# Weights and rows of the next stage loaded early, and a tile's threshold search kept in one round

**Profile.** How to read it: one execution, slowest core, us unless ns; L and a number is a source line. 1 busy time by engine, 2 the same in 40 slices (tenths; PEclk the granted TensorE clock), 3 DMA queues, 4 the chain that set the end, 5 groups by cost and what they waited for, 6 DMA issues and landing times.

```text
span 2669.6 us, 41950 instructions; the slowest of 8 cores (2632.3 to 2669.6 us)
## 1 busy us (share of the span) xinstructions
PE 2036.6 (76%) x13107; PEld 998.9 (37%) x13107; DVE 1004.6 (38%) x1852; ACT 931.3 (35%) x1562; POOL 901.5 (34%) x1499
## 2 busy tenths in 40 slices
PE   1999999980448888535677888888755199999996
PEld 1544444430224444311233334544322054544443
DVE  0312532250224444316677664245532131253224
ACT  1222411120124444315576675356643032141111
POOL 1101531061225556515444433134453300153015
PEclk9999999995779999855678786565566599999998
DMA  9676478438985658370101123711011445634402
GB/s 172 98 118 97 140 150 145 80 126 147 137 164 152 157 152 151 92 146 21 41 31 42 35 58 91 142 43 41 31 44 40 130 87 100 123 100 110 80 16 95
DMA packets 215809, 261.89 MB, mean 98 GB/s; under 512 B 121701, under 2 KB 150122, under 8 KB 214314
## 3 DMA queue, kind: packets, MB, share of 16 engines
q0 software_dynamic: 55424, 115.11, 27.6%
q1 hardware_dynamic: 160170, 144.10, 18.0%
HBM read 301.11 MB, written 77.07 MB: 142 GB/s over the span
## 4 chain that ended last, share of the span: by engine, by line
PE 51%; POOL 10%; issue 10%; DVE 8%; DMA 6%; ACT 6%; SPq 5%; another core or an unknown queue 2%; POOLq 0%; DVEq 0%; ACTq 0%
PE p_pA L575 12%; PE p_pB L581 12%; PE p_pY L615 7%; PE p_Gb L812 5%; PE p_P L1528 3%; PE p_P L1464 2%; PE p_P L1466 2%; DMA s_BIG<-w_condP 2%; SPq L765 2%; ACT s_JA L1554 2%; POOL s_XO L349 1%; PE p_Yc L1405 1%; ACT s_E L1561 1%; POOL s_Tc L1755 1%
## 5 line engine op out<-in xcount | busy, mean ns | idle before, releaser
L575 PE MATMUL p_pA<-s_BIG 128*128 128x512 bf16 (+1 forms) x1760 | 369.1, 353 | 16.7 <-ACT s_S L426 7.6
L581 PE MATMUL p_pB<-s_BIG 128*128 128x512 bf16 (+1 forms) x1760 | 363.4, 350 | 0.0
L495 DVE TENSOR_TENSOR s_H<-s_S,p_pB 128x512 bf16<-128x512 f32 (+1 forms) x220 | 133.5, 608 | 541.0 <-PE p_pB L581 531.0
L615 PE MATMUL p_pY<-s_WD,s_H 128*128 128x512 bf16 x1496 | 326.1, 379 | 5.3 <-DVE s_H L495 4.2
L426 ACT ACTIVATE s_S<-p_pA 128x512 f32<-128x512 f32 (+1 forms) x220 | 117.2, 534 | 525.2 <-PE p_pA L575 525.2
L1628 DVE TENSOR_SCALAR_CACHE_REDUCE s_JD<-s_I,s_BS 128x256 bf16<-128x256 f32 (+14 forms) x270 | 235.8, 873 | 167.3 <-POOL s_BS L1727 158.5
L812 PE MATMUL p_Gb<-s_WI,s_XMb 128*128 128x512 bf16 (+1 forms) x1224 | 269.4, 368 | 3.6 <-DVE s_XMb L982 2.9
L1554 ACT ACTIVATE s_JA<-s_I,s_BS 128x256 bf16<-128x256 f32 (+14 forms) x270 | 222.1, 822 | 133.7 <-POOL s_BS L1727 90.1
L1561 ACT ACTIVATE s_E<-p_P 128x1024 bf16<-128x1024 f32 x153 | 155.8, 1018 | 229.3 <-PE p_P L1466 157.8
L575 PEld LDWEIGHTS p_pA<-s_BIG 128*128 128x128 bf16 x1760 | 159.0, 99 | 186.4 <-issue 30.8
L581 PEld LDWEIGHTS p_pB<-s_BIG 128*128 128x128 bf16 x1760 | 160.6, 99 | 170.6 <-issue 7.8
(11 more groups left out here) (197 smaller groups left out, 2687.9 us busy)
## 6 DMA issues: line engine op xcount, KB each, us to landing
s_BIG<-f1gu POOLq DMA_DIRECT2D x44, 512.0 KB, 7.0
s_BIG<-f2gu POOLq DMA_DIRECT2D x44, 512.0 KB, 6.2
s_BIG<-w_condP POOLq DMA_DIRECT2D x36, 512.0 KB, 8.9
ct_scratch<-s_PO SPq DMA_DIRECT2D x40, 256.0 KB, 2.6
s_XR<-xin SPq DMA_DIRECT2D x17, 512.0 KB, 6.0
xs_scratch<-s_XO SPq DMA_DIRECT2D x17, 512.0 KB, 3.9
s_TAB<-k_rtab SPq DMA_DIRECT2D x17, 512.0 KB, 5.9
s_XRc<-xs_scratch SPq DMA_DIRECT2D x17, 512.0 KB, 3.7
```

Of the source, the lines that this page charges most:

```text
L495: e.tensor_tensor(out=H[:, st[2], s0:s0 + sn], in0=S[m % 2][:, 0:sn], in1=pB[m % 2][:, 0:sn], op=ALU.mult).then_inc(*hit(s + "_h", m))
L575: ins = e.matmul(pA[m % 2][:, 0:sn], lhsT=w[:, 0, kc, :], rhs=xmT[:, kc, s0:s0 + sn], start=(kc == 0), stop=(kc == 7))
L581: ins = e.matmul(pB[m % 2][:, 0:sn], lhsT=w[:, 1, kc, :], rhs=xmT[:, kc, s0:s0 + sn], start=(kc == 0), stop=(kc == 7))
L615: ins = e.matmul(pY[half][:, :], lhsT=H[:, f, l0:l0 + 128], rhs=WD[:, f, half * 512:(half + 1) * 512], start=(f == 0), stop=(f == NFC - 1))
```

**Starting point.**

- time before, median of 3 runs: 2679.2 us (2677.66 to 2682.34)
- profiled execution: its own time / span of its slowest core: 2670.86 / 2669.6 us
- spans of the 8 cores: 2632.3 to 2669.6 us
- TensorE busy with matmuls: 2036.6 us, 76%
- VectorE / ScalarE / GpSimd busy: 1004.6 / 931.3 / 901.5 us
- bytes moved by the DMA engines: 261.89 MB, mean 98 GB/s
- stage seams, by TensorE's first work of the next stage: 682.8, 1135.5 and 2135.3 us

**Task.**

```python
def encoder_layer(x, c, ..., past):
    mod = silu(c) @ w_cond + b_cond            # nine rows of 1024 per sequence: shifts, scales, gates
    x = post_norm(x, swiglu(modulate(x, sh1, sc1), f1_gate, f1_up, f1_down), 1.0 + gt1, 0.5, ln1_g, ln1_b)
    z = modulate(x, sh2, sc2) @ w_in           # 4168 columns: retention q,k,v,gate | attention q,k,v | indexer
    # retention: chunks of 64, per-head norm, swish gate
    # attention: index_score = sum_h iw[h] * relu(iq[h] @ ik.T / 8); top_k 256 of it, softmax over those keys
    x = post_norm(x, [o_ret, o_att] @ w_out, 1.0 + gt2, 1.0, ln2_g, ln2_b)
    x = post_norm(x, swiglu(modulate(x, sh3, sc3), f2_gate, f2_up, f2_down), 1.0 + gt3, 0.5, ln3_g, ln3_b)
# post_norm(x, out, gate, w, g, b) = layer_norm(2**0.25 * x + w * gate * out, g, b)
# d_model 1024, d_ff 2816, 8 attention heads of 64, 8 indexer heads of 64, 4 retention heads of 128
```

**Patch.** Feed-forward 1 leaves five of the nine pieces of w_in on their way into the tile `BIG`, which now outlives the stage, once its second block no longer reads it. Stage 2 loads its first rows ahead of its constants, and issues its copy of the cached values in sixteen parts spread over the tiles, where it was four at the start. The indexer keys stay in SBUF from stage 2 to 3, and the first two tiles' indexer queries and diagonals are made at the end of stage 2. The gate rows of stages 3 and 4 are written to memory in stage 1 and read back as broadcasts, in place of small matmuls and copies. Feed-forward 2 reads its first nine row tiles (bf16 already) through SyncE's queue ahead of all else. All 18 bisection steps of a tile are in round r+1, and the tile is attended in round r+2, so stage 3 has 20 rounds where it had 21. The diff, cut to its core:

```diff
@@ -170,14 +170,17 @@
-def fence(c):
+def fence(c, keep=()):
     tk = c.tk
+    names = [name for name in tk.sems if name not in keep]
     for e in (c.nc.tensor, c.nc.scalar, c.nc.vector, c.nc.gpsimd, c.nc.sync):
-        for name in tk.sems:
+        for name in names:
             if tk.count[name] > 0:
                 e.wait_ge(*tk.own(name))
-    tk.retire(list(tk.sems))
+    tk.retire(names)
@@ -213,7 +216,7 @@
         if f == 9:
-            o += [("m", 2), ("rows",)] if which == 1 else [("rows",)]
+            o += [("m", 2), ("rows",)] if which == 1 else []
     for i in range(9):
@@ -228,7 +231,7 @@
     if which == 1:
-        o.append(("m", 5))
+        o += [("m", 5), ("gr", 0), ("gr", 1)]
     o += [("d", 9 + i) for i in range(8)]
@@ -241,6 +244,14 @@
     return items
+def gate_rows(c, e, GB, i, name):
+    hit = c.tk.hit
+    e.dma_start(out=GB[:, 0, :], in_=c.GR[i][0:1, :].partition_broadcast(128)).then_inc(*hit(name, 0, 16))
+    for b in range(4):
+        e.dma_start(out=GB[32 * b:32 * b + 32, 1, :], in_=c.GR[i][1 + b:2 + b, :].partition_broadcast(32)).then_inc(*hit(name, 1 + b, 16))
...
@@ -298,6 +310,9 @@
         def sp(e):
+            if which == 2:
+                for t in range(9):
+                    e.dma_start(out=H[:, 13 + t, 0:1024], in_=x_bf[t * 128:(t + 1) * 128, :]).then_inc(*hit(s + "_xb%d" % ((t > 0) + (t > 3)), t, 16))
             if which == 1:
@@ -308,7 +323,13 @@
             e.dma_start(out=LNB[:], in_=A[lnb].partition_broadcast(128)).then_inc(*hit(s + "_lnb", 0, 16))
+            if which == 2:
+                gate_rows(c, e, GB, 1, s + "_gb")
             for st in order:
+                if st[0] == "gr":
+                    i = st[1]
+                    e.wait_ge(*at(s + "_gq", (i, 1)))
+                    e.dma_start(out=c.GR[i], in_=GROW[i][0:5, :]).then_inc(*hit(s + "_gst", i, 16))
                 if st[0] == "d":
@@ -356,12 +377,12 @@
                 nxt += 1
-            for t in range(4):
+            for t in range(4 if which == 1 else 0):
                 xload(e, t, H[:, 13 + t, 0:1024])
...
                 nxt += 1
-            for t in range(4, 9):
+            for t in range(4, 9 if which == 1 else 4):
                 xload(e, t, H[:, 13 + t, 0:1024])
@@ -382,6 +403,10 @@
                     xload(e, t, XB[t % 3][:])
+                if st[0] == "d" and st[1] == 9 and which == 1:
+                    e.wait_ge(*at(s + "_b", (1, NFC - 1, 1)))
+                    for g in range(5):
+                        e.dma_start(out=c.BIG[:, g * 4096:(g + 1) * 4096], in_=A["w_inP"][g]).then_inc(*hit("sw_w%d" % g, 0, 16))
                 if st[0] == "d":
...
@@ -581,6 +617,13 @@
                     ins.then_inc(*hit(s + "_b", st[1:]))
+                elif k == "gr":
+                    e.wait_ge(*at(s + "_mod", 5))
+                    for half in range(2):
+                        e.wait_ge(*(at(s + "_ye", (8, half)) if st[1] == 0 else at(s + "_gq", (0, half))))
+                        for q in range(4):
+                            ins = e.transpose(pY[half][0:5, q * 128:(q + 1) * 128], c.MODT[:, (5 + 3 * st[1]) * 8 + half * 4 + q, :], c.identf[:])
+                        ins.then_inc(*hit(s + "_gg", (st[1], half)))
                 elif k == "rows":
...
@@ -621,7 +669,7 @@
         pool(nc.gpsimd)
-        fence(c)
+        fence(c, keep=["sw_w%d" % g for g in range(5)] if which == 1 else ())
@@ -665,6 +713,21 @@
+def first_queries(c, e, r):
+    hit, t = c.tk.hit, TILES[r]
+    e.wait_ge(*c.tk.at("b_as%d" % (t % 2), t))
+    e.wait_ge(*c.tk.at("b_iw%d" % (t % 2), t))
+    e.dma_start(out=c.iqT[r][:].rearrange("p a b -> p (a b)"), in_=c.ATS[t][:, 1024:1536]).then_inc(*hit("c_iq%d" % r, ("q", r), 16))
+    e.dma_start(out=c.IW[r][:], in_=c.IWS[t]).then_inc(*hit("c_iq%d" % r, r, 16))
+def first_diagonal(c, e, r):
+    e.wait_ge(*c.tk.at("c_iq%d" % r, r))
+    e.tensor_tensor(out=c.DIAG[r][:], in0=over(c.identb[:], 1, [128, 8, 128]), in1=over(c.IW[r][:], 2, [128, 8, 128]),
+                    op=ALU.mult).then_inc(*c.tk.hit("c_diag", r))
 def second_stage(c):
@@ -672,7 +735,8 @@
         ps = lambda name, shape, dt=F32: c.ps(es, name, shape, dt)
-        WI = [sb("WI%d" % g, [128, 8, n], BF16) for g, n in enumerate(G_N)]
+        WI = [c.BIG[:, g * 4096:(g + 1) * 4096].rearrange("p (k n) -> p k n", k=8) for g in range(5)]
+        WI += [sb("WI%d" % g, [128, 8, G_N[g]], BF16)[:] for g in range(5, 9)]
         LC = sb("LC", [128, 2, 8])
...
@@ -739,12 +803,12 @@
         def sp(e):
+            load(e, 0)
             for i, (dst, src) in enumerate(((LC, "lnc1"), (GC, "gc"), (CMASK, "cmask"), (ACOS, "acos"), (ASIN, "asin"))):
...
                 e.dma_start(out=S0[b][:], in_=A["sret"][b].rearrange("h k v -> k h v")).then_inc(*hit("b_s0", b, 16))
-            for t in range(2):
-                load(e, t)
+            load(e, 1)
             for st in order:
@@ -771,6 +835,8 @@
                     e.dma_start(out=c.CTS[u], in_=PO[u % 2][:].rearrange("p a b -> p (a b)")).then_inc(*hit("b_ps%d" % (u % 2), u, 16))
+            for r in range(2):
+                first_queries(c, e, r)
             e.wait_ge(*at("b_s32", 15))
...
@@ -1050,15 +1117,13 @@
         def pool(e):
-            for g, n in enumerate(G_N):
-                e.dma_start(out=WI[g][:].rearrange("p k n -> p (k n)"), in_=A["w_inS"] if g == 7 else A["w_inP"][g if g < 7 else 7]).then_inc(*hit("sw_w%d" % g, 0, 16))
-                if g in (3, 6, 8):
-                    pload(e, (3, 6, 8).index(g))
+            for g in range(5, 9):
+                e.dma_start(out=WI[g].rearrange("p k n -> p (k n)"), in_=A["w_inS"] if g == 7 else A["w_inP"][g if g < 7 else 7]).then_inc(*hit("sw_w%d" % g, 0, 16))
+                if g > 5:
+                    pload(e, g - 6)
             e.wait_ge(*at("b_s0", 3))
...
                 e.tensor_copy(out=S0b[b][:], in_=S0[b][:]).then_inc(*hit("b_s0b", b))
-            for b in range(4):
-                e.dma_start(out=c.CVS[b], in_=A["cv"][b]).then_inc(*hit("sw_cv", b, 16))
             for st in order:
@@ -1109,6 +1174,11 @@
                     pload(e, st[1] + 3)
+                if k == "p" and st[1] % 2 == 0 and 2 <= st[1] < 34:
+                    b, q = (st[1] - 2) // 8, (st[1] - 2) // 2 % 4
+                    e.dma_start(out=c.CVS[b][q * 512:(q + 1) * 512, :], in_=A["cv"][b][q * 512:(q + 1) * 512, :]).then_inc(*hit("sw_cv", (b, q), 16))
+            for r in range(2):
+                first_diagonal(c, e, r)
@@ -1119,7 +1189,7 @@
         pool(nc.gpsimd)
-        fence(c)
+        fence(c, keep=("c_iq0", "c_iq1", "c_diag"))
@@ -1161,10 +1231,10 @@
     rank = {t: i for i, t in enumerate(TILES)}
-    att = [[] for _ in range(NT + 4)]
+    att = [[] for _ in range(NT + 3)]
     due = []
     for g, (t, n) in enumerate(units):
-        r = rank[t] + 3
+        r = rank[t] + 2
         att[r].append(("Q", g))
@@ -1186,17 +1256,14 @@
     order = []
-    for r in range(NT + 4):
+    for r in range(NT + 3):
         streams = []
...
             t = TILES[r - 1]
-            streams.append([("b0", t)] + ([("bk", t, k) for k in range(9)] if t >= 2 else []))
-        if 0 <= r - 2 < NT:
-            t = TILES[r - 2]
-            streams.append(([("bk", t, k) for k in range(9, NIT)] if t >= 2 else []) + [("b9", t)])
+            streams.append([("b0", t)] + ([("bk", t, k) for k in range(NIT)] if t >= 2 else []) + [("b9", t)])
         streams.append(att[r])
...
@@ -1286,21 +1349,18 @@
                 e.wait_ge(*at(*readers[n - 2]))
-            elif n < 2:
-                e.wait_ge(*at("c_gb", 2 + n))
             return P[n % 2]
...
             e.dma_start(out=POW2[:], in_=A["pow2"]).then_inc(*hit("c_p2", 0, 16))
-            e.dma_start(out=LNG[:], in_=A["ln2g"].partition_broadcast(128)).then_inc(*hit("c_lng", 0, 16))
-            e.dma_start(out=LNB[:], in_=A["ln2b"].partition_broadcast(128)).then_inc(*hit("c_lnb", 0, 16))
-            e.dma_start(out=IKT[:], in_=c.ATS[:, :, 1536:1664].rearrange("t p n -> p t n")).then_inc(*hit("c_ikt", 0, 16))
-            iload(e, 0)
-            iload(e, 1)
             for t in range(NT):
...
                 e.dma_start(out=V[:, t, :, 0:64], in_=c.VTS[t].rearrange("p (h d) -> p h d", d=64)).then_inc(*hit("c_kt%d" % (t // 4), ("v", t), 16))
+                if t == 3:
+                    gate_rows(c, e, GB, 0, "c_gb")
+                    e.dma_start(out=LNG[:], in_=A["ln2g"].partition_broadcast(128)).then_inc(*hit("c_lng", 0, 16))
+                    e.dma_start(out=LNB[:], in_=A["ln2b"].partition_broadcast(128)).then_inc(*hit("c_lnb", 0, 16))
             ikload(e, 0)
...
@@ -1452,7 +1502,9 @@
                             e.wait_ge(*at("c_nb4", 0))
-                            for i in range(5):
+                        for i in range(t // 4 + 1):
+                            if i not in loaded:
+                                loaded.add(i)
```

(64 more changed lines are left out.)

**Estimate beforehand.** TensorE was taken to bound both feed-forward stages, the change acting on its idle time at three seams and in light rounds of stage 3. -65 - 15 - 22 + 27 = -75 gave 2604 us, between 2560 and 2645 in 8 cases of 10.

**Effect.** Change in run time: +4.0%.

The changed kernel takes 2791.22 us (median of 4 runs) against 2680.77 us: a ratio of 1.0398, interval 1.0362 to 1.0434. It is 4% slower. Ratios here leave out runs that another state of the chip disturbed; the medians beside them do not. The profiled execution's slowest core spans 2788.3 us, 118.7 us more than before.

The account below looks back on a forecast made before the run.

Parts of the forecast that it names:

- the search: Stage 3: 18 bisection steps in a row cost +72 and +10 us, less what the dropped round saves; net +27 us.
- heavy rounds can hide this behind matmuls: Stage 3: rounds with much matmul work cover the 18 serial steps (at least 41 us); the lightest three at either end can't.
- the six lightest rounds: Stage 3, three rounds at either end: the serial steps cost some 12 us more each, +72 us.
- blocking elsewhere: Stage 3, outside the lightest three rounds at either end: the serial steps cost +10 us.
- strongest case for the other side: Serial steps pace all fifteen searched rounds, giving back over 100 us, and stage 2 starves: about 2700 us; slower 0.04.
- the spread copy: Stage 2: copying the cached values across tiles, at a DMA share already 0.59, gives back 15 us of the saving.
- A round less: Stage 3: the round that goes saves about 40 us at the end and 15 us at the start.
- The first seam: Feed-forward 1 into stage 2: TensorE's waits of 89.96 and 22.02 us shrink by 80, 15 given back; net -65 us.
- The second seam: Stage 2 into stage 3: the third tile's queries held TensorE 19.44 us; key loads stay ahead of it; -15 us.
- The third seam: Stage 3 into feed-forward 2: of 44.31 us idle before the first transpose, early row loads and no gate matmuls save 22.

**Why the prediction was wrong.**

The forecast was 2604 us, 75 us faster; the kernel took 2791.22, 110 us slower. The sign failed on one term, the search: a net loss of 27 us had been forecast for it, and stage 3 grew by 191.

**The main cause.** A tile's 18 bisection steps are a chain: two counts, three GpSimd instructions, the next counts. Put into one round with nothing of a second tile between them, every step holds up ScalarE and VectorE, and TensorE behind them. With only the order of stage 3 changed the kernel took 2865.43 us against 2676.4, and stage 3 was 184 us longer. With the chain loosened so that each count uses the threshold of one step earlier (which picks other keys, but takes not one instruction less), the changed kernel took 2616.13 us instead of 2791.22. VectorE's idle time ahead of its counts went 167.3 us before, 415.7 after, 159.8 loosened.

**The step that failed: "heavy rounds can hide this behind matmuls".** The prediction had the cost right where nothing overlaps (2.27 us a step, 41 us for 18) and charged it to the six lightest rounds at 12 us each, for a net +27 us with what a shorter pipeline saves. A round in fact grew by 14.8 us in the mean of fourteen: the three lightest at either end by 102 us together, for 72 forecast, and the eight between them by 105, for 10 forecast as blocking elsewhere. A heavy round does have more matmul time than the chain is long: one of 75.7 us has TensorE busy for 57.7, and 18 of its steps, at 2.81 us each with the longer counts, are 50.6. But each engine takes its work in one fixed order. When ScalarE's next instruction is a count whose threshold is 1.67 us away, or 8.85 us away because a layer norm stands between, the exponentials and score copies behind that count wait too, and TensorE waits for the PSUM buffers that those would free: ahead of the score matmuls it waited 60.9 us for VectorE's copies, where it had been 28.8. What is lost so is added to the round. The page of the Trainium skill "PSUM — Partial Sum Buffer", section "Engine vs sequencer instructions", says that the queues of ScalarE, VectorE and GpSimd are strictly first in, first out; these traces agree: ScalarE's next exponential starts only right behind the count that waited 8.85 us (at 1456.66 us, the one before it at 1444.83), and loosening the wait of the counts alone, with all else in its place, took 168 us out of stage 3 (1157.9 to 990.0).

**The prediction's strongest case for the other side named the mechanism.** It said that the single chain would set the pace of all fifteen searched rounds and give back over 100 us, for about 2700 us; a slower kernel was given a chance of 0.04. The loss came in all rounds as it said and was about twice as large. Its other half did not happen: the spread copy of the cached values did not starve stage 2, whose window of 200 us kept its 170 us of TensorE at a DMA share of 0.84 instead of 0.59.

**A round less was counted as a saving, of 55 us, and the closer pairing that comes with it was a cost.** With the search in one round but the attention still three rounds behind the scores the kernel took 2816.68 us; with the attention two rounds behind and a round less it took 2865.43, with stage 3 40 us longer (1150.6 against 1110.2). In the second the mask is ready only as the search ends, and the attention needs it at once: TensorE waited 71.2 us for masks, and in the first not at all. That this wait makes up the 40 us is read from the traces, not tried by itself. In the changed kernel the part of stage 3 behind the last search's bound became 21 us shorter, where 40 had been forecast, and the part before the first one 6 us longer, where 15 had been forecast as saved.

**The first seam was right in size.** -65 us net was forecast. The trace shows +23.4 in feed-forward 1 and -92.4 in stage 2, so -69. The terms were not, so that the sum fits is in part luck. Of the two waits that the prediction named, 89.96 and 22.02 us, 68 us went where 80 had been forecast. Another 18 us came from a wait of 22.11 us between them that it had not named. The loss of 15 us forecast for the spread copy does not show, and the 23 us in feed-forward 1, put at nothing, came with the early load. The loads of w_in ran beside the down projections, a residual's load came 17 us late, and TensorE waited 12.88 us in turn; the rest of the 23 us is not shown to be theirs (VectorE's timeline after):

```profile
561.46 1.23 DVE L544 SCALAR_TENSOR_TENSOR s_T<-s_XR,s_T 128x1024 f32<-128x1024 f32 x1 [17.03 <-DMA s_XR<-xin]
```

**The second seam gave nothing of its 15 us.** The load of indexer keys and the gate matmuls went, and the first tile started 14 us after the last transposes of stage 2 where it had been 32. But the third tile's queries are still issued behind seventeen pairs of key and value loads, to which gate and norm rows were added, and it began 67.3 us after those transposes where it had been 62.7.

**The third seam and the gate rows gave 3.7 us of 22.** The rows came early, and TensorE's wait for the first of them fell from 44.31 to 24.38 us. But the scale and shift that they are multiplied with need a small constant. It is now issued behind nine row loads and took 25.93 us to land, where it had been issued ahead of them and took 2.80, and TensorE waited a second time (chain of the third seam after, then TensorE's timeline):

```profile
2238.63 25.93 DMA s_LC<-lnc
2265.37 1.24 DVE s_XF L492
```

```profile
2268.18 1.01 PE L596 MATMUL p_tp<-s_identb,s_H 128*128 128x128 bf16 x8 [17.84 <-DVE s_BIG L495]
```

Taken alone the early loads, with the search left in two rounds, made the kernel about 57 us faster (ratio 0.9787), nearly all of it at the first seam, where 102 us had been forecast for the three seams.

**What to carry to other kernels.**

Here a chain of small dependent steps cost time in every round in which its counts stood in the fixed order of engines that others need; that a round had enough other work did not hide it. Two independent chains interleaved hid most of it at no cost in instructions, and so would a chain that may run a step behind itself, where the result allows it. A small constant that the first rows need is worth a place ahead of the row loads, by the traces; no run tried it. Before a pipeline is made a round shorter, look at which result would then be used in the round right after it is made, and how late in its round it comes.

**What the runs showed of the hardware.**

Three GpSimd instructions on 128x1 elements take 0.27, 0.30 and 0.38 us with 0.17 to 0.18 between them, and with the way to them and back a step costs 1.67 us of ScalarE's time beside a count of 1.04. The granted clock of TensorE in stage 3, as a share of full speed, was 0.65 before, 0.59 with the serial search, 0.64 with the chain loosened, for the same matmuls: 677.3, 713.8 and 669.4 us busy. A load of 8 KB issued right behind nine row loads of the same queue took 25.93 us to land, where the same load took 2.80 us when it was issued ahead of them.
